# Streaming encoder step on eight cores: the sample stage of the attention rebuilt so that its outputs come out turned

## The chip, the cores and the metric

The kernel runs on the 8 cores of one Trainium2 chip, the same program on each. No core waits for another. The time is the device time of the slowest core in microseconds, and the median over runs is compared.

## What is computed

One layer of a streaming encoder for two groups of requests: a prompt of 2048 tokens with 16 meta tokens ahead, whose query tiles are shared out over the cores (two tiles of 128 a core), and eight sample streams of 16 new tokens on 1024 cached ones, one a core. Group A is sparse attention: 8 heads of 64 over one shared K/V head, each query restricted to its 256 best keys by an index score. Group B is differential attention: 4 heads, two maps each, values of 128 columns, then a norm per head.

```python
# group A
logits = einsum('bqhd,bqkd->bqhk', qa, k_sel) * DH_A ** -0.5 - slope * dist
o_a = softmax(logits) @ v_sel
# group B
p = softmax(logits_b, axis=-1)
a = p[:, :, 0] - lam * p[:, :, 1]
o_b = einsum('bhql,blhe->bqhe', a, vb)
# both
o_b = _rmsnorm(o_b, subln_g) * (1.0 - lam_init)
h = h + concat(o_a, o_b) @ w_o
```

Everything is fp32. Behind the attention come the output projection, a norm, a squared-ReLU MLP and a final norm.

## The kernel before

The program is five stages, each its own block with a barrier behind it: `project_values`, `project_keys`, `attend_sample`, `attend_prompt`, `feed_forward`. Order on an engine is the order written in the code of that engine; semaphores are the only other order. An fp32 matmul (not fp32r) is two instructions on PE, each with its weight load; a transpose is one. `fill` (L234) issues matmuls of no use, to keep PE active across waits.

`attend_sample` works on 128 rows, which are (head, token) for group A and (head, map, token) for group B, by 1040 keys. Group 0 in its code is B, group 1 is A. PE: `logits(0)` (4 heads by 3 banks, L1375), `logits(1)` (L1383 to L1388), both into the PSUM tile LG, so that A's wait for DVE to have taken B's. DVE `take(g)` moves logits to X[g] with the row maximum, ACT takes the exponential with the sum of the row. `apply(g)` turns X[g] by nine transposes of 128 keys in banks of four, four and one (L1400), ACT copies each bank to PT (L1463), and PE multiplies: PT is stationary and the values VS move, 512 columns for B and 64 for A (L1410), so the result has the 128 rows in partitions. DVE `output(g)` scales by the inverse sums and the factor of the map (1 or minus lambda) into blocks of a wide tile OW, cleared by POOL; a matmul with `join` adds the rows that belong to one token (L1435); for B ACT squares the heads (L1471), POOL raises to -0.5, DVE applies gain and factor (L1538); then the 16 rows by 1024 columns are turned back in two rounds of four transposes (L1442) and copied to OT (L1477), whose columns of the sample the feed forward reads.

SP loads, in this order: two heads of cached keys, all cached values (one load), the 16 new rows of values, the queries QA of the next stage (four loads), and, once B's logits are done, the table `dist_early` to DTn, where B's first two key heads lay. PE waits for the values behind its first four transposes.

In the gaps of this stage the choice of the 256 best keys for the prompt is finished. A halving is a count over all keys of a tile (2064 for `far`) and three small steps; ACT does seven, four ahead of the exponentials and three between its copies. `close` is eleven steps on DVE (q 0 to 10; q 3 a count, q 5, 8, 9, 10 passes over the keys, q 6 a scan). For the tile `near` they all run in the sample stage, the last of them needs DTn; for `far`, q 0 to 4 run there and the rest in `attend_prompt`, one in each turn g of DVE's loop (`FAR_EARLY`).

`attend_prompt` has 32 jobs (a head map by a tile), on PE: 5 fills, the logits of jobs 0 to 3, then `apply(g)`, in which the logits of job g + 4 stand between transposes and products. A bank of logits is free once DVE has taken the one before the last. DVE's turn g takes job g + 3 and finishes job g - 1; ACT takes the exponentials of two jobs ahead and copies transposed banks.

## Time and profile before

| | us |
|---|---|
| median of 3 runs | 784.03 (782.97 to 790.79) |
| the profiled execution, slowest core | 784.65 |
| its span, core 4 | 782.8 |
| spans of the other cores | 771.2 to 782.4 |
| sample stage on core 4, within its span | 327.5 to 368.3 |
| mean granted clock of PE, core 4 | 0.974 |

The page gives, for the slowest core, the busy time of each engine (PE 726.9 us, its weight loads PEld 683.1, DVE 512.4, ACT 459.5, POOL 125.9), the span in 40 slices, the chain of waits, and groups of instructions by line. All times in the sections below count from the start of the span. A slice is 19.6 us, so the sample stage fills the end of slice 17, slice 18 and most of slice 19. Fills count as busy.

### The profile page before, as it was taken

The numbers are of one execution on the slowest core, as the hardware profiler recorded it, in microseconds if no ns is written. First come the engines' busy times: TensorE is split into PE (matmuls) and PEld (weight loads), VectorE is DVE, ScalarE is ACT, GpSimd is POOL, SyncE is SP. The second block draws the span as 40 slices with busy tenths as digits, with TensorE's granted clock in tenths as the row PEclk, the third lists the DMA queues.
The fourth block names the chain that finished last, engine by engine and source line by source line (L and its number), as shares of the span: only waits on it lengthen the run. The fifth ranks groups of instructions, "written<-read, shape, count | busy, mean of one in ns | idle before, by whom it ended". The sixth has DMA issues, their size and how long they took to land. (4 is left out here: it accounts for less than half of the span.)

```text
span 782.8 us, 13246 instructions; the slowest of 8 cores (771.2 to 782.8 us)
## 1 busy us (share of the span) xinstructions
PE 726.9 (93%) x4918; PEld 683.1 (87%) x4918; DVE 512.4 (65%) x995; ACT 459.5 (59%) x838; POOL 125.9 (16%) x234
## 2 busy tenths in 40 slices
PE   5899999999869899898999999997899999999995
PEld 4688999999759899745899899997899999999995
DVE  3656888777769986644878733585657666554552
ACT  5635556597765699783556465765546555543430
POOL 0332222123317666200000000000000000000000
PEclk9999999999989999989999999998999999999998
DMA  8984476235185663480931200001855555555511
GB/s 261 295 294 144 149 241 188 103 127 185 57 216 157 179 176 95 120 228 5 254 108 27 56 2 28 2 1 53 275 165 162 180 170 175 179 183 165 183 60 58
DMA packets 47903, 111.65 MB, mean 143 GB/s; under 512 B 10432, under 2 KB 25088, under 8 KB 47200
## 3 DMA queue, kind: packets, MB, share of 16 engines
q1 hardware_dynamic: 45472, 103.03, 44.4%
q0 software_dynamic: 2368, 7.79, 2.6%
q8 instruction: 39, 0.64, 0.3%
q14 instruction: 24, 0.20, 0.1%
HBM read 96.26 MB, written 13.42 MB: 140 GB/s over the span
## 5 line engine op out<-in xcount | busy, mean ns | idle before, releaser
L633 PE MATMUL vacc<-vw_hi,vhi 128*128 128x352 f32 (+1 forms) x272 | 89.3, 328 | 1.9 <-DVE vz L849 1.9
L633 PE MATMUL vacc<-vw_lo,vhi 128*128 128x352 f32 (+1 forms) x272 | 88.2, 324 | 0.0
L633 PE MATMUL vacc<-vw_hi,vlo 128*128 128x352 f32 (+1 forms) x272 | 88.0, 324 | 0.0
L2175 DVE TENSOR_TENSOR fw_lo<-fw_raw,fw_hi 128x1024 fp32r<-128x1024 f32 x42 | 51.4, 1224 | 36.9 <-ACT fw_hi L2131 36.9
L2059 PE MATMUL facc<-fa_hi,fw_hi 128*128 128x272 f32 x256 | 74.4, 290 | 0.0
L2059 PE MATMUL facc<-fU_hi,fw_hi 128*128 128x272 f32 x256 | 74.2, 290 | 0.0
L2059 PE MATMUL facc<-fa_hi,fw_lo 128*128 128x272 f32 x256 | 74.1, 289 | 0.0
L2059 PE MATMUL facc<-fU_hi,fw_lo 128*128 128x272 f32 x256 | 74.1, 289 | 0.0
L2059 PE MATMUL facc<-fU_lo,fw_hi 128*128 128x272 f32 x256 | 73.7, 288 | 0.0
L2059 PE MATMUL facc<-fa_lo,fw_hi 128*128 128x272 f32 x256 | 73.7, 288 | 0.0
L1152 PE MATMUL kacc<-kx_hi,kw_hi 128*128 128x416 f32 x160 | 58.3, 364 | 10.7 <-DVE kw_lo L1212 6.4
L2131 ACT ACTIVATE fw_hi<-fw_raw 128x1024 fp32r<-128x1024 f32 x42 | 44.2, 1051 | 34.4 <-PE facc L2059 27.3
L1834 ACT ACTIVATE OT<-pTP 128x512 f32<-128x512 f32 (+1 forms) x64 | 33.8, 555 | 49.5 <-PE pTP L1740 49.1
L1755 PE MATMUL pPV<-pV,OT 128*128 128x64 f32 (+2 forms) x464 | 60.3, 273 | 0.3 <-ACT OT L1834 0.3
L1755 PEld LDWEIGHTS pPV<-pV,OT 128*128 128x128 f32 (+1 forms) x464 | 57.4, 191 | 1.8 <-issue 0.8
L1152 PE MATMUL kacc<-kx_hi,kw_lo 128*128 128x416 f32 x160 | 57.2, 358 | 0.0
L1152 PE MATMUL kacc<-kx_lo,kw_hi 128*128 128x416 f32 x160 | 56.7, 354 | 0.0
L1818 ACT ACTIVATE pX<-pX,pmx 128x1040 f32<-128x1040 f32 (+1 forms) x32 | 50.8, 1588 | 8.5 <-DVE pmx L1876 8.5
L633 PEld LDWEIGHTS vacc<-vw_hi,vhi 128*128 128x128 f32 (+1 forms) x272 | 50.4, 185 | 3.1 <-DVE vz L849 2.2
L2175 DVE TENSOR_TENSOR fw_lo<-S_all,fw_hi 128x1024 fp32r<-128x1024 f32 x29 | 35.4, 1224 | 24.0 <-ACT fw_hi L2131 23.9
L633 PEld LDWEIGHTS vacc<-vw_lo,vhi 128*128 128x128 f32 (+1 forms) x272 | 50.4, 185 | 0.8
L633 PEld LDWEIGHTS vacc<-vw_hi,vlo 128*128 128x128 f32 (+1 forms) x272 | 50.4, 185 | 0.8
(298 smaller groups left out, 1950.1 us busy)
## 6 DMA issues: line engine op xcount, KB each, us to landing
fw_raw<-w_blocks SPq DMA_DIRECT2D x42, 512.0 KB, 3.5
S_all<-w_blocks SPq DMA_DIRECT2D x30, 512.0 KB, 3.5
DTn<-x_groups SPq DMA_DIRECT2D x40, 208.0 KB, 4.0
vraw<-x_tiles SPq DMA_DIRECT2D x16, 512.0 KB, 4.3
vx_row<-x SPq DMA_DIRECT2D x16, 512.0 KB, 5.2
values<-vz POOLq DMA_DIRECT2D x16, 352.0 KB, 3.5
keys<-late SPq DMA_DIRECT2D x20, 208.0 KB, 2.3
pV<-values SPq DMA_DIRECT2D x4, 1024.0 KB, 15.7
```

The lines of the kernel that those rows point to most:

```text
L633: mm = pe.matmul(acc[u % 3][0:rows, 0:HALF_Z], xs[i % 2][:, c, 0:rows], ws[:, c, cols], start=(c == 0 and j == 0), stop=(c == DC - 1 and j ...
L1152: mm = pe.matmul(acc[s % 4][:, 0:TG], ws[:, b, c, :], xs[i % XR][:, :], start=(c == 0 and j == 0), stop=(c == DC - 1 and j == 2))
L1755: mm = pe.matmul(pv[:, 0:size], PTr[n % 3][0:rows, j - 4 * k, :], V[0:rows, j, a:a + size], start=(j == 0), stop=(j == nb[t] - 1))
L1818: act.activation(X[g % XB][:, 0:n_of[t]], X[g % XB][:, 0:n_of[t]], ACT.Exp, bias=mx[:, g % 4, k:k + 1], scale=-1.0, accum_out=sm[:, g % 4: ...
L1834: act.activation(PTr[n % 3][0:rows, 0:size, :], TP[bank_use[("p", n)] % 2][0:rows, 0:size, :], ACT.Copy).then_inc(s_pt, 1)
L2059: mm = pe.matmul(acc[u % ACC][:, 0:T], w[s % WR][:, c, :], a, start=first and i == 0, stop=last and i == 2)
L2131: act.activation(w_hi[s % WR][:, :, :], w_raw[s % RAW], ACT.Copy).then_inc(s_whi, 1)
L2175: dve.tensor_tensor(w_lo[s % WR][:, :, :], w_raw[s % RAW], w_hi[s % WR][:, :, :].bitcast(F32), ALU.subtract).then_inc(s_wlo, 1)
```

## The change

In `attend_sample` group A goes first (`ORDER`); its logits go to the tile TP, so that neither group waits for the other's bank. DVE multiplies A's exponentials by the inverse sums before they are turned. For B, the nine turns are no transposes but matmuls with X stationary and a moving tile JB of 64 columns: `join` (now 128 rows by (head, token)) times inverse sum times the map's factor. So division, minus lambda and the addition of the two maps happen within the turn. The products have the values stationary and the turned probabilities moving: for A one product a block, with A's 64 value columns loaded twice side by side and 128 columns moving; for B four a block, a head each, with 16 columns moving. Outputs have the channel in partitions, as OT wants it; ACT copies A's to OT, and B's stay in PSUM for the next stage, which there takes their squares, a sum over channels by a matmul with ones, the power on POOL, a spreading matmul, and writes OT. OW, both joins, O and both rounds of transposes back go. All fills in the stage go but the first six; the next stage has 3 in place of 5.

The load of the cached values becomes two, with A's columns twice. Of ACT's halvings, one stands ahead of the first exponential, three behind it, one at the end of the stage and the last in `attend_prompt`; one is DVE's now. All eleven close steps of `far` move to `attend_prompt`, spread over its turns 0 to 7 (`CLOSE_AT`). A column load of the gain, 128 by 4 B, is new there.

```diff
-FAR_EARLY = 5
+FAR_AT_START = 1
+FAR_BESIDE = 3
...
-        VS = sb("VS", [P, NB + 1, VCOLS])
+        VS = sb("VS", [P, NB + 1, DH + VCOLS])
...
+        TP_flat = TP[:, :, :].rearrange("p b c -> p (b c)")
+        ORDER = (1, 0)
...
-            sp.dma_start(VS[:, 0:NB, :], cache_v).then_inc(s_v, 16)
-            sp.dma_start(VS[0:Q, NB, :], z_out[PKEYS:ROWS, 2 * DH:ZCOLS]).then_inc(s_vn, 16)
+            for at, cols in ((DH, VCOLS), (0, DH)):
+                sp.dma_start(VS[:, 0:NB, at:at + cols], cache_v[:, :, 0:cols]).then_inc(s_v, 16)
+                sp.dma_start(VS[0:Q, NB, at:at + cols], z_out[PKEYS:ROWS, 2 * DH:2 * DH + cols]).then_inc(s_vn, 16)
             load_queries(sp, QA, qT, 0, 0, s_qa)
-            sp.wait_ge(s_qk, 1)
+            sp.wait_ge(s_qk, 2)
...
-                        if h == NK:
-                            fill(pe, TP[:, 2, :], KA, 4)
...
-                    fill(pe, TP[:, 2, :], KA, 4)
-                    pe.wait_ge(s_lx, 1)
-                    pe.wait_ge(s_dr, 2)
...
+                        if a == 0:
+                            pe.wait_ge(s_dr, 2)
+                        mm = pe.matmul(TP_flat[:, a:a + size], SPr[:, :], DAr[:, a:a + size], start=False, stop=True)
                 mm.then_inc(s_qk, 1)
...
+                        if g == 1:
+                            tr = pe.transpose(TP[0:rows, n % 3, (j % 4) * P:(j % 4 + 1) * P], keys, idn[:, :])
+                        else:
+                            tr = pe.matmul(TP[0:rows, n % 3, (j % 4) * JW:(j % 4 + 1) * JW], keys, JB[:, :],
+                                           start=True, stop=True)
                     tr.then_inc(s_tr, 1)
...
                         rows = min(P, SKEYS - j * P)
-                        v = VS[0:rows, j, DH:VCOLS] if g == 0 else VS[0:rows, j, 0:DH]
-                        mm = pe.matmul(PV[g][:, 0:VCOLS - DH if g == 0 else DH], PT[n % 3][0:rows, j % 4, :], v,
-                                       start=(j == 0), stop=(j == NB))
+                        if g == 1:
+                            mm = pe.matmul(PV[0][:, 0:P], VS[0:rows, j, 0:P], PT[n % 3][0:rows, j % 4, :], start=(j == 0), stop=(j == NB))
+                            continue
+                        for h in range(H_B):
+
+                            mm = pe.matmul(PV[1][:, h * Q:(h + 1) * Q], VS[0:rows, j, P + h * DV_B:P + (h + 1) * DV_B],
+                                           PT[n % 3][0:rows, j % 4, h * Q:(h + 1) * Q],
+                                           start=(j == 0 and h == 0), stop=(j == NB and h == H_B - 1))
...
+                turns(0)
+                if i == 0:
+                    pe.wait_ge(s_v, 32)
+                    pe.wait_ge(s_vn, 32)
                 for k in range(1, NG):
-                    transposes(k)
-                    if (g, k) == (0, 1):
-                        fill(pe, TP[:, 2, :], KA, 4)
+                    turns(k)
                     products(k - 1)
                 products(NG - 1)
 
-            fill(pe, TP[:, 2, :], KA, 6)
-            logits(0)
-            logits(1)
+            fill(pe, PV[1][:, :], KA, 6)
+            for g in ORDER:
+                logits(g)
             apply(0)
             apply(1)
...
-                pe.wait_ge(s_out, g + 1)
-                pe.matmul(JOINED[g], join[:, :], OW[g][:, :], start=True, stop=True).then_inc(s_join, 1)
...
+            def exponentials(i):
+
+                g = ORDER[i]
+                act.wait_ge(s_nm, i + 1)
                 act.activation(X[g][:, :], X[g][:, :], ACT.Exp, bias=nm[:, g:g + 1], scale=sl[:, 1 - g:2 - g],
                                accum_out=sm[:, g:g + 1]).then_inc(s_ex, 1)
+
+            lambda_exponentials(act, lv, s_lam)
+            left = iter(range(HALVINGS - FAR_LATE, HALVINGS - 3))
+            for _ in range(FAR_AT_START):
+                choice.halve_on_scalar(act, far_late, next(left))
+            exponentials(0)
+            for _ in range(FAR_BESIDE):
+                choice.halve_on_scalar(act, far_late, next(left))
             for n in range(2 * NG):
+                if n == NG:
+                    exponentials(1)
...
-                    choice.halve_on_scalar(act, far_late, HALVINGS - len(FAR_BESIDE) + FAR_BESIDE.index(n))
-            act.wait_ge(s_join, 1)
...
-                act.activation(OM[:, :], JOINED[0][:, h * DV_B:(h + 1) * DV_B], ACT.Square,
-                               accum_out=fs[0:Q, h:h + 1]).then_inc(s_fq, 1)
...
+                width = P if n < NG else JW
+                act.activation(PT[n % 3][0:rows, 0:len(blocks), 0:width],
+                               TP[0:rows, n % 3, 0:len(blocks) * width].rearrange("p (j q) -> p j q", q=width),
+                               ACT.Copy).then_inc(s_pt, 1)
...
+            for odd in range(2):
+                part = slice(odd * DH, (odd + 1) * DH)
+                act.activation(OT[part, 0:4, 2 * P:OWN],
+                               PV[0][part, 0:P].rearrange("p (c o q) -> p c o q", o=2, q=Q)[:, :, odd, :],
+                               ACT.Copy).then_inc(s_oa, 1)
+            choice.halve_on_scalar(act, far_late, HALVINGS - 2)
...
+            def divide_a():
+
+                dve.wait_ge(s_ex, 1)
+                dve.reciprocal(ri[:, 1:2], sm[:, 1:2]).then_inc(s_ri, 1)
+                dve.wait_ge(s_ri, 1)
+                dve.tensor_scalar(X[1][:, :], X[1][:, :], ri[:, 1:2], None, ALU.mult).then_inc(s_xn, 1)
+
+            def divide_and_join_b():
+
+                dve.wait_ge(s_ex, 2)
+                dve.reciprocal(ri[:, 0:1], sm[:, 0:1]).then_inc(s_ri, 1)
+                dve.wait_ge(s_ri, 2)
+                dve.wait_ge(s_rw, 1)
+                dve.tensor_scalar(JB[:, :], join, ri[:, 0:1], rw[:, :], ALU.mult, ALU.mult).then_inc(s_jb, 1)
 
...
             minus_lambda(dve, lv, s_lam)
-            close(near, range(8))
+            dve.wait_ge(s_lam, 5)
+            dve.scalar_tensor_tensor(rw[:, :], sl[:, 5:6], lv[:, 5:6], sl[:, 4:5], ALU.mult, ALU.add).then_inc(s_rw, 1)
+            close(near, range(4))
             take(0)
-            close(near, range(8, 10))
+            close(near, range(4, 5))
+            divide_a()
+            close(near, range(5, 10))
             take(1)
+            divide_and_join_b()
+            choice.halve_on_vector(dve, far_late, HALVINGS - 3)
             dve.wait_ge(s_dt, 16)
             close(near, range(10, CLOSE))
-            output(0)
-            close(far, range(3))
-            output(1)
-            dve.wait_ge(s_gb, 1)
-            dve.wait_ge(s_join, 1)
-            close(far, range(3, FAR_EARLY))
...
     free_semaphores(nc, ph.sems)
+    return PV[1]
...
+        CLOSE_AT = (range(0, 3), range(3, 4), range(4, 6), range(6, 7), range(7, 8), range(8, 9), range(9, 10),
+                    range(10, CLOSE))
+        far_late = choice.rows(2, S_all[:, FAR_AT:], DTf[:, :], None, X[3][:, n_of[0]:n_of[1]].bitcast(I8)[:, 0:n_of[1]])
+        turned = sample_heads[:, 0:JW]
+        stat, spread_out = sample_heads[0:JW, P:P + 1], sample_heads[:, 2 * P:2 * P + JW]
...
+            sp.dma_start(g_sample[:, :], sub_column).then_inc(s_gs, 16)
...
+            pool.memset(ones[:, :], 1.0).then_inc(s_half, 1)
+            pool.wait_ge(s_se, 1)
+            pool.tensor_tensor(fq[:, 1:2], fq[:, 0:1], half[0:JW, 0:1], ALU.pow).then_inc(s_sr, 1)
...
+                    if k == 0 and done == 1:
+                        pe.wait_ge(s_sc, 1)
...
-            fill(pe, PV[1][:, :], KA, 5)
+            fill(pe, PV[0][:, :], KA, 3)
             for g in range(AHEAD):
                 logits(g)
+            pe.wait_ge(s_half, 2)
+            pe.wait_ge(s_sq, 2)
+            pe.matmul(stat, SQ[:, :], ones[:, :], start=True, stop=True).then_inc(s_st, 1)
...
+                if g == 0:
+                    pe.wait_ge(s_sr, 1)
+                    pe.matmul(spread_out, fq[:, 1:2].to_broadcast([JW, P]), idn[0:JW, 0:JW], start=True,
+                              stop=True).then_inc(s_sp, 1)
...
+            act.activation(SQ[:, :], turned, ACT.Square).then_inc(s_sq, 1)
+            act.wait_ge(s_gs, 16)
+            act.activation(OG[:, :], turned, ACT.Copy, scale=g_sample[:, :]).then_inc(s_sq, 1)
             softmax(0)
             softmax(1)
+            choice.halve_on_scalar(act, far_late, HALVINGS - 1)
             lambda_exponentials(act, lv, s_lam)
...
+            dve.wait_ge(s_st, 1)
+            dve.tensor_scalar(fq[:, 0:1], stat, 1.0 / DV_B, EPS, ALU.mult, ALU.add).then_inc(s_se, 1)
...
-                if FAR_EARLY + g < CLOSE:
-                    choice.close(dve, far, FAR_EARLY + g)
+                if g == 0:
+                    dve.wait_ge(s_sp, 1)
+                    dve.wait_ge(s_sq, 2)
+                    dve.scalar_tensor_tensor(OT[:, 4:8, 2 * P:OWN], spread_out.rearrange("p (h q) -> p h q", q=DEC_SEQ),
+                                             1.0 - LAM_INIT, OG[:, :].rearrange("p (h q) -> p h q", q=DEC_SEQ),
+                                             ALU.mult, ALU.mult).then_inc(s_sc, 1)
+                for q in CLOSE_AT[g] if g < len(CLOSE_AT) else ():
+                    choice.close(dve, far, q)
...
```

## Rows read from the trace of the kernel before

**Rows 1.** Page, part 2, tenths busy and granted clock in 40 slices
```profile
...
PE   5899999999869899898999999997899999999995
...
PEclk9999999999989999989999999998999999999998
...
```

**Rows 2.** Windows, core 4: length, busy of PE, PEld, DVE, ACT, POOL, granted clock, DMA share, GB/s
```profile
...
327.50:368.30 40.80, 38.35 (x132) 21.01 (x133) 22.00 (x50) 27.41 (x50) 2.34 (x5) 0.92 0.47 124
343.50:344.00 0.50, 0.50 (x4) 0.50 (x4) 0.43 (x1) 0.00 (x0) 0.00 (x0) 0.50 1.03 211
397.00:414.00 17.00, 17.00 (x141) 16.30 (x141) 11.39 (x27) 10.20 (x21) 0.00 (x0) 1.00 0.28 63
...
```

**Rows 3.** Timeline, sample stage: start, length, engine, line, operation, count, idle before
```profile
...
329.05 3.95 PE L1375 MATMUL sLG<-DTn,QBs 128*128 128x512 f32 x12
...
329.20 0.43 SPq L1342 DMA_DIRECT2D sVS<-cache_v  x1
...
330.76 0.41 PEld L1375 LDWEIGHTS sLG<-DTn,QBs 128*128 128x128 f32 x3 [0.24 <-issue]
...
345.59 0.72 PEld L1400 LDWEIGHTS sTP<-idn,sX 128*128 128x128 f32 x4 [1.41 <-DMA sVS<-cache_v]
...
350.67 1.24 DVE L227 SCALAR_TENSOR_TENSOR S_all<-sD,DTn 128x1040 f32<-128x1040 int16 x1 [5.59 <-DMA DTn<-dist_early]
...
352.77 4.65 PE L1410 MATMUL sPV<-sVS,sPT 128*128 128x512 f32 x10
...
357.35 0.86 PEld L1400 LDWEIGHTS sTP<-idn,sX 128*128 128x128 f32 x8 [0.76 <-issue]
...
359.64 1.33 PEld L1410 LDWEIGHTS sPV<-sVS,sPT 128*128 128x128 f32 x10
...
365.46 0.32 PEld L1442 LDWEIGHTS sTP<-idn,sO 16*128 16x128 f32 x4 [0.45 <-ACT sO L1474]
...
367.84 0.96 PE L234 MATMUL sTP<-KA 128*128 128x512 f32 x3
...
```

**Rows 4.** Groups by line and shape, 327 to 372: busy in all, mean ns, idle before
```profile
...
L185 ACT ACTIVATE sfar_junk<-S_all,choice_v 128x2064 int8<-128x2064 f32 x7 | 14.0, 2007 | 0.1
L234 PE MATMUL sTP<-KA 128*128 128x512 f32 x34 | 10.8, 446 | 2.7 <-PEq L79 2.7
...
L1455 ACT ACTIVATE sX<-sX,snm,sl 128x1040 f32<-128x1040 f32 x2 | 2.5, 1248 | 3.5 <-DVE snm L1493 3.5
...
L196 ACT ACTIVATE choice_v<-choice_v,choice_widths 128x1 f32<-128x1 f32 x6 | 2.3, 387 | 0.2
...
L190 ACT ACTIVATE choice_v<-choice_v,choice_limits 128x1 f32<-128x1 f32 x6 | 1.8, 294 | 0.2
...
L1463 ACT ACTIVATE sPT<-sTP 16x128 f32<-16x128 f32 x2 | 0.5, 266 | 0.9 <-PE sTP L1400 0.8
...
```

**Rows 5.** DMA issues, 327 to 372: count, KB each, us to landing
```profile
...
pV<-values SPq DMA_DIRECT2D x1, 288.0 KB, 3.8
...
pidn<-ident SPq DMA_DIRECT2D x1, 64.0 KB, 2.1
...
```

**Rows 6.** Timeline, start of the prompt stage, columns as in rows 3
```profile
...
370.15 1.98 PE L234 MATMUL pPV<-KA 128*128 128x512 f32 x5 [1.35 <-PEq L79]
...
374.70 1.17 ACT L1818 ACTIVATE pX<-pX,pmx 128x1040 f32<-128x1040 f32 x1 [6.54 <-DVE pmx L1876]
...
378.28 0.20 ACT L1274 ACTIVATE plv<-plv 128x2 f32<-128x2 f32 x1 [0.64 <-DVE plv L1267]
...
379.03 0.70 DVE L1876 CUSTOM_DVE_ANT_0 pX<-pLG,S_all 128x520 f32<-128x520 f32 x1
...
382.91 0.69 DVE L1876 CUSTOM_DVE_ANT_0 pX<-pLG,S_all 128x520 f32<-128x520 f32 x1
...
384.64 4.45 DVE L219 TENSOR_TENSOR_SCAN DTn<-DTn 128x2064 int16<-128x2064 int16 x1
...
389.73 0.54 PEld L1720 LDWEIGHTS pLG<-KA,QA 128*128 128x128 f32 x4 [1.52 <-DVE pmx L1876]
...
```

More of the change, by code:

```diff
@@ L1289, in attend_sample @@
     NB = PAST // P
-    W = H_A * DH
     banks = [(0, 512), (512, 512), (PAST, Q)]
@@ L1304, in attend_sample @@
         PT = [sb(f"PT{i}", [P, 4, P]) for i in range(3)]
-        OW = [sb(f"OW{i}", [P, W]) for i in range(2)]
-        OM = sb("OM", [Q, DV_B])
-        O = sb("O", [Q, D_MODEL])
+        JB = sb("JB", [P, H_B * Q])
         LJ = sb("LJ", [P, 2 * DH])
         lv = sb("lv", [P, 8])
-        half = sb("half", [P, 4])
         mx, nm, sm, ri = (sb(n, [P, 2]) for n in ("mx", "nm", "sm", "ri"))
         rw = sb("rw", [P, 1])
-        fs = sb("fs", [P, 8])
         LG = ps("LG", [P, 3 * 512])
@@ L1330, in attend_sample @@
         far_junk = sb("far_junk", [P, SLOT_KEYS[1]], I8)
-        FAR_BESIDE = (0, 1, 2)
         far_late = choice.rows(2, S_all[:, FAR_AT:], DTf[:, :], None, far_junk[:, :])
-        far = choice.far_end(S_all, DTn, DTf)
         block = ctx.enter_context(nc.Block())
@@ L1350, in _ @@
                 sp.wait_ge(n, 16 * -(-(ROWS // TG * KBLK - i) // len(keys_sent)))
-        @block.gpsimd
-        def _(pool):
-            for i in range(2):
-                pool.memset(OW[i][:, :], 0.0).then_inc(s_zero, 1)
-            pool.memset(half[:, :], -0.5).then_inc(s_half, 1)
-            pool.wait_ge(s_half, 1)
-            pool.wait_ge(s_fq, H_B)
-            pool.tensor_scalar(fs[0:Q, 4:8], fs[0:Q, 0:4], 1.0 / DV_B, EPS, ALU.mult, ALU.add).then_inc(s_fe, 1)
-            pool.wait_ge(s_fe, 1)
-            pool.tensor_tensor(fs[0:Q, 4:8], fs[0:Q, 4:8], half[0:Q, :], ALU.pow).then_inc(s_fr, 1)
         @block.tensor
@@ L1428, in _ @@
+            for g in ORDER:
+                logits(g)
             apply(0)
             apply(1)
-            pe.wait_ge(s_lx, 2)
-            for g in range(2):
-                if g == 1:
-                    fill(pe, TP[:, 2, :], KA, 6)
-                pe.wait_ge(s_out, g + 1)
-                pe.matmul(JOINED[g], join[:, :], OW[g][:, :], start=True, stop=True).then_inc(s_join, 1)
-            for k, landed in ((0, s_oa), (1, s_fo)):
-                fill(pe, TP[:, 2, :], KA, 2 + 3 * k)
-                pe.wait_ge(landed, 1)
-                pe.wait_ge(s_pt, 2 * NG)
-                for j in range(4):
-                    c = 4 * k + j
-                    tr = pe.transpose(TP[:, k, j * Q:(j + 1) * Q], O[:, c * P:(c + 1) * P], idn[0:Q, 0:Q])
-                tr.then_inc(s_ft, 1)
@@ L1444, in _ @@
-            fill(pe, TP[:, 2, :], KA, 3)
         @block.scalar
@@ L1572, in applied @@
         return g % JOBS < H_A or g % 2 == 1
+    JW = H_B * DEC_SEQ
     with ExitStack() as ctx:
@@ L1594, in attend_prompt @@
         fs = sb("fs", [P, 8])
+        fq = sb("fq", [JW, 2])
+        ones = sb("ones", [P, 1])
+        g_sample = sb("g_sample", [P, 1])
+        SQ, OG = sb("SQ", [P, JW]), sb("OG", [P, JW])
         idn = sb("idn", [P, P])
@@ L2351 @@
     spread = (row[None, :] % DEC_SEQ == np.arange(DEC_SEQ)[:, None]).astype(np.float32)
+    head_token = row // (2 * DEC_SEQ) * DEC_SEQ + row % DEC_SEQ
+    joins = (head_token[:, None] == np.arange(H_B * DEC_SEQ)[None]).astype(np.float32)
     w_down = given["w_down"][0]
@@ L2361 @@
         "slopes": np.stack([slope_a, slope_b, -slope_a, -slope_b, 1 - odd, odd], 1).astype(np.float32),
-        "spread": spread, "join": plain(spread.T),
+        "spread": spread, "join": joins,
         "lambdas": every_partition(np.stack([given[n][0] for n in
                                              ("lambda_q1", "lambda_k1", "lambda_q2", "lambda_k2")])),
-        "sub_gain": every_partition(given["subln_g"][0]),
+        "sub_gain": every_partition(given["subln_g"][0]), "sub_column": by_partition(given["subln_g"][0]),
         "w_blocks": plain(np.concatenate([column_blocks(given["w_o"][0]), column_blocks(given["w_up"][0]), down_blocks])),
```

109 lines of the change are left out of this document (35 added, 74 removed).

## The prediction

> **What bounds the kernel now.** I read the 40 slices first [rows 1]: PE is 9 tenths busy or more nearly everywhere, so a stage is worth what it adds to PE's course, and the granted clock of the slices dips four times, one of them in slice 18, in the middle of the changed stage. Then the windows by stage [rows 2]: the sample stage (`attend_sample`) takes 327.5 to 368.3 us on core 4, with PE busy 38.35 of 40.8 us. That number deceives: the timeline [rows 3] shows that much of it is fills (L234, 34 instructions, 10.8 us [rows 4]) placed to bridge waits. So I looked for what the stage really waits for. On core 4 it is a transfer: the second four transposes start at 345.59, behind the landing of the cached values, issued at 329.20. From that landing to the first PE work of the next stage, at 370.15 [rows 6], everything is a chain: products of group B (9 products of 512 columns, two instructions each), group A, the two joins, two rounds of transposes back. The granted clock was 0.50 at 343.5, and 0.92 on the mean of the stage [rows 2].
>
> **The sum, sample stage, on core 4 of the profiled execution.** Order of PE now: 6 fills, group A logits, group B logits, transposes of A. The 4 heads of B take about 8.3 us (12 instructions in 3.95 [rows 3], twice, with their waits for the weights) and A, with six wide instructions, about 3.5. All this ends near 341, before the values are there, so its reordering gains nothing by itself, and the removed fills there only become idle time.
>
> Landing of the values. The load is cut in two: 1024 rows of 2304 B in place of 128 of 18 KB, and then another 1024 of 256 B (the 64 value columns of A twice). `turns(1)` waits for both. The nearest row for 256 B pieces is the next stage's load of V: 288 KB in 3.8 us to landing [rows 5], where a 64 KB load that is nothing but latency takes 2.1. So the copy adds about 2 us, between 0 (it fits between other packets) and 3.8. QA, DTn and what waits for them shift alike. I take 345.6 + 2.0 = 347.6. Meanwhile ACT has one halving ahead of the exponential and three behind it, each 2.01 + 0.19 + 0.29 + 0.39 us [rows 4], that is until about 344.5; its copy of the first bank is then just in time. DVE's five close steps and `take(1)` are over at 345.
>
> From there to the start of B: four transposes (0.72 us at the low clock [rows 3]), 4 products of A with 128 columns, 8 instructions. The trace has none of them; a 512 column instruction takes about 0.46 us (4.65 for 10 [rows 3]), a quarter is 0.11, and twice that at half clock: 1.7. One transpose 0.2. Then ACT copies the 16-row bank (0.27 [rows 4] and a gap of 0.1), and only behind this copy, in its queue, stands B's exponential, 1.25 + 0.19 [rows 4]. DVE inverts and scales the 128x64 join, two short operations that I put at 0.8 with their gaps. That is 5.1 us in which B waits for A: 352.7. This is the new wait; before, B's exponential was done while the values were in flight.
>
> B itself: 9 blocks of X times the join, 18 instructions of 64 columns, 0.11 each as the 64 column products of A have it (10 loads in 1.33 us, [rows 3]): 2.0. One copy that nothing hides: 0.45. Then 9 blocks by 4 heads, 36 products, 72 instructions of 16 columns. Their price is that of the weight load: three loads around the 16 column piece of the logits stand 0.11 apart (0.41 us for 3, the last lasts 0.19 [rows 3]); transposes out of 16 rows show 0.06 (4 in 0.32). I take 0.11, since those loads are of the same full 128 rows in fp32: 7.9 us, against 18 x 0.46 = 8.3 before for B at full clock. PE ends at 352.7 + 2.0 + 0.45 + 7.9 = 363.0 at full clock. But PE has stood still for six us ahead of 347.6. I let the low level last through the first 4 us of B, which costs 2.0: 365.0. Removed behind it: the four and eight DVE scalings of OW, two joins, four squares, the pow on POOL (1 us), two rounds of transposes and their copies, all of which lay behind B's and A's products, up to 368.8 [rows 3]. The step from the last fill's end (367.84 + 0.96) to 370.15 is 1.3 us, and stays. So the next stage begins at 366.3 instead of 370.15: -3.8.
>
> ACT's two 64-partition copies and its halving (2.9) run beside B's last products; DVE's own halving (about 2.9) and the last close step of `near`, which needs DTn (landed at 350.7, now about 353), end near 358. Without that cover they would cost up to 2 us.
>
> **The prompt stage.** Two fills less: -0.8 (5 take 1.98 [rows 6]). ACT's last count of the far rows, 2.2 us, stands behind `softmax(1)` and ahead of the lambda exponential, which ran at 378.28 [rows 6]; it comes to about 379.1. DVE's `minus_lambda` and, behind it, the mean of squares and `take(3)` wait for it: 379.03 becomes 380.2. The logits of job 4 stand in PE's queue ahead of the products of job 0 and wait for that take, so PE is 1.2 late. Next, DVE waits in g = 0 for the spread matmul, which stands behind PE's whole `apply(0)`: `take(4)` begins near 385.6 instead of 382.91. To this come close steps 0 to 4 (the count of step 3 alone over 2 us, as ACT's [rows 4]), which DVE did before in the sample stage, beside PE. The 4.45 us scan, which already held PE for 1.52 us at 389.73 [rows 6], moves two jobs later, where it holds PE again. Following the jobs one by one (397 to 414 holds four: PE 4.3 us each, DVE 11.39 in all with two close steps of some 2.3, so 1.7 to 2 and a close step each), I get PE 3.0 us behind after the fifth job, with the saved fills counted. PE was busy 17.00 of 17.00 us from 397 to 414 [rows 2], so nothing takes this back. Bounds: below -0.8 (all hidden), above +5 (2.9 us of close steps and 2.7 of lateness, less the fills).
>
> SQ, OG and the load of the gain (128 x 4 B, a 2.1 us latency, issued second) lie before `softmax(0)`, which started at 374.70, 4.6 us into the stage [rows 6]; hidden, by about 1 us.
>
> Sum: -3.8 + 3.0 = -0.8. The profiled execution took 784.65 (span 782.8 and 1.85 around it), so 783.85; the median is 0.6 below the profiled one, so **783.2 us**.
>
> **A rule to set against it.** The load of the values is cut into shorter rows; [rows 5] put 256 B rows at about 2 us. The Trainium skill, "DMA: Bandwidth & Descriptors", section "Specifications", asks for transfers of 512 B or more for line rate and says that shorter ones cost a read-modify-write; whether it applies to reads into SBUF no row here tells. By it the copy would be at the dear end, 3.8 us instead of 2.0, and the sum 785.0.
>
> **The rivals.**
> *Forecast, 0.50:* 783.2; own range 780.5 to 786.
> *The clock stays at its low level through B, 0.20.* For: it fell at 343.5 although PE had fills and products [rows 2], PE now stands still for about six us, all fills between are gone, and B's products have only 16 columns. Against: 64 column products with transposes and logits between kept it at 1.00 from 397 to 414 [rows 2]. Price: a transpose went from 0.11 (8 loads in 0.86) to 0.18 (4 in 0.72, the last lasting 0.19 [rows 3]) and a wide instruction to twice its time, so each of 90 instructions costs 0.07 to 0.11 more, 6.3 to 9.9, of which 2.0 is in the sum: 788 to 791, taken as 789.5. It turns the sum to a loss as soon as about 8 to 11 instructions more than I counted run slow (0.8 by 0.07 to 0.11). This is the rival of the other sign. The Trainium skill, "TensorE: Matmul & The Clock Gate", section "What's actually happening", names the idle state as the one at 1.2 GHz and activity as what lifts it; by that the wait ahead of B is paid twice, and the time is this rival's.
> *The prompt stage hides what it gets, 0.20.* DVE had 5.6 us free from 397 to 414, PE's queue is four jobs deep. Then the prompt term is about 0 or -0.8 and the time is 779.5 to 780.5. Against: the waits of PE's logits for DVE just at this place [rows 6].
> *Narrow products are cheap, 0.10:* 0.06 each in place of 0.11 gives 3.6 us: 779.6.
>
> **How the numbers follow.** A measurement of this kernel can tell about 1%, 7.8 us, from no change. Below 776.2 needs the two cheap rivals together and an early landing: 0.06. Above 791.9 needs the low clock at its dear end and a late landing or a late prompt stage: 0.08. Within 1%: 0.86. The 8 in 10 range reaches to the cheap rivals with a little on top, 778, and over most of the clock rival, 790.
>
> **What would show it.** In the changed profile: the landing of the second part of the values 2 us later than the first could have; B's exponential starting right behind the copy of A's third bank and about 5 us of thin PE work; 72 loads spaced 0.11; granted clock 0.50 from about 345 into B's products and 1.00 before their end; the sample stage shorter by about 4 us on cores 2 and 4; in the prompt stage `take(4)` some 2.7 us later in relation to the stage's start, and the scan holding PE in job 4. If the values land early on the slowest core, or if DVE's wait for the spread matmul is covered, I am too high; if the clock stays low, too low.

## The result, and the profile after

The changed kernel takes 788.43 us on the median (786.13 to 802.04, 20 runs) beside 784.37 (780.74 to 790.79) for the kernel before: ratio 1.005, 95% interval 1.004 to 1.0061. That is slower by half a per cent; I had forecast 783.2. Some executions of every kernel here run longer at a lower clock on one half of the chip or on both; the ratios leave them out. The two profiled executions, 784.65 and 788.81, differ by as much as the medians do, so the traces can be used to see where the time went. First the cores of the changed kernel, then parts 1 and 2 of its page.

```profile
core 0: 781.5 us, clock 0.955
core 1: 787.0 us, clock 0.953
...
core 3: 779.9 us, clock 0.963
core 4: 777.1 us, clock 0.966
```

```profile
PE 730.5 (93%) x4943; PEld 696.5 (88%) x4943; DVE 510.8 (65%) x986; ACT 455.9 (58%) x827; POOL 124.4 (16%) x231
...
PE   5899999999879989989999999997899999999995
...
PEclk9899999999989998985989999999899999999997
```

In the line of the granted clock slice 18 is at 8, slice 19 at 5 and slice 21 at 8, where the page of before had one dip near the sample stage, in slice 18 [rows 1]. (Slices 16 and 29 hold stretches at 0.81, of which more below.) The mean clock is 0.953 to 0.966 on the eight cores; before, core 4 had 0.974. So I cut each core's span at the first instruction of the sample stage (ACT's conversion of SP), at POOL's first memset of the prompt stage, and at that of the feed-forward stage. The means over the eight cores of one profiled execution each, in us (the kernels E1 to E11 are those of the next section):

| kernel | ratio to before (95%) | sample | prompt | feed-forward |
|---|---|---|---|---|
| before | | 41.3 | 172.1 | 237.8 |
| changed | 1.0050 (1.0040 to 1.0061) | 40.3 | 176.6 | 239.2 |
| E1 fills in the waits | 1.0053 (1.0031 to 1.0075) | 41.4 | 175.5 | 238.2 |
| E2 and between B's blocks | 1.0078 (1.0059 to 1.0098) | 42.1 | 177.6 | 237.6 |
| E3 closes back | 1.0071 (1.0050 to 1.0092) | 41.1 | 178.6 | 238.2 |
| E6 before, no fills | 1.0061 (1.0039 to 1.0084) | 43.0 | 174.3 | 238.5 |
| E7 wide products | 1.0007 (0.9987 to 1.0027) | 36.9 | 176.2 | 238.4 |
| E8 spread matmul early | 1.0042 (1.0016 to 1.0068) | 40.8 | 175.6 | 238.5 |
| E4 closes back, spread early | 1.0023 (1.0009 to 1.0036) | 40.9 | 174.8 | 238.3 |
| E9 = E7 + E4 | 0.9970 (0.9949 to 0.9991) | 36.7 | 173.3 | 238.0 |
| E10 = E9 with fills | 0.9985 (0.9961 to 1.0009) | 38.5 | 173.6 | 238.0 |
| E11 values loaded once | | 41.0 | 175.5 | 238.0 |

The sample stage gave 1.0 where I had 3.8. On cores 2 and 4, which I had named, it gave 2.8 and 2.1. The prompt stage lost 4.5 where I had 3.0. The feed-forward stage is 1.4 longer, in code that did not change. In this one execution the granted clock has a third level, 0.81, on all eight cores: early in the feed-forward stage for 4.3 to 15.1 us, 10.9 on the mean, and on six of them once more ahead of the sample stage. No other profiled execution of this document has it. Core 1 ahead of the sample stage, then core 0 in the feed-forward stage (start:end, length, PE busy with its instructions, granted clock, DMA share, GB/s):

```profile
300.40:315.30 14.90, 14.90 (x72) 0.81 0.34 102
...
557.70:572.60 14.90, 14.90 (x109) 0.81 0.72 211
```

A busy PE loses 0.19 of such a stretch, so I estimate up to 2.0 us of the stage on the mean of the cores. That is enough for the 1.4.

The windows of the sample stage and of the start of the prompt stage (start:end, length, PE busy with its instructions, granted clock, DMA share, GB/s), core 1 of the changed kernel:

```profile
326.20:366.90 40.70, 36.76 (x156) 0.73 0.52 131
...
349.00:351.00 2.00, 2.00 (x18) 1.00 0.01 2
351.00:353.00 2.00, 2.00 (x15) 0.68 0.04 8
353.00:355.00 2.00, 2.00 (x11) 0.50 0.00 0
...
357.20:366.00 8.80, 8.80 (x41) 0.50 0.00 0
366.90:372.90 6.00, 5.97 (x23) 0.56 0.68 146
```

Before, the stage had 0.92 on its mean [rows 2]; now it has 0.73. From 353 on PE is busy without a gap, at 0.50, that is at 1.2 GHz, until the stage is over, and 0.56 is the mean of the first six us of the next. The timeline of the same core shows what runs there:

```profile
340.69 0.64 PE L1390 MATMUL sTP<-idn,sX 128*128 128x128 f32 x4
...
344.30 0.42 PEld L1390 LDWEIGHTS sTP<-idn,sX 128*128 128x128 f32 x4 [3.22 <-DMA sVS<-cache_v]
...
344.80 1.84 PE L1402 MATMUL sPV<-sPT,sVS 128*128 128x128 f32 x8
...
346.89 0.27 ACT L1453 ACTIVATE sPT<-sTP 16x128 f32<-16x128 f32 x1 [1.29 <-PE sTP L1390]
347.06 1.24 ACT L1434 ACTIVATE sX<-sX,snm,sl 128x1040 f32<-128x1040 f32 x1
...
348.62 0.32 DVE L1493 TENSOR_SCALAR sJB<-joins,sri,srw 128x64 f32<-128x64 f32 x1
...
348.99 2.00 PE L1392 MATMUL sTP<-sJB,sX 128*128 128x64 f32 x16
...
350.77 6.10 PEld L1406 LDWEIGHTS sPV<-sPT,sVS 128*128 128x128 f32 x32
...
357.23 8.72 PEld L1406 LDWEIGHTS sPV<-sPT,sVS 128*128 128x128 f32 x40 [0.20 <-issue]
...
357.93 2.02 ACT L186 ACTIVATE sfar_junk<-S_all,choice_v 128x2064 int8<-128x2064 f32 x1
```

Up to 351 it goes as written down ahead: B's exponential (347.06) behind the copy of A's third bank (346.89), JB, and B under way (348.99) 4.7 us after the values have landed (344.30), where I had 5.1; 16 of the turns in 2.00 us. Then come the 36 narrow products, 72 instructions. The last 40 loads stand 0.22 apart (8.72 by 40); I had 0.11. ACT's last halving is done at 360.8 and PE alone sets the end, at 366.

On core 1 the clock was at 1.00 when the narrow products began, and on cores 0, 5 and 7 as well; there it fell 0.8 to 2.9 us later. On cores 2, 3, 4 and 6 it had fallen before them, by 0.2 to 6.1 us, and then stayed low under them until the stage was over. Core 6 is the plainest of these; its narrow products begin at 350.89:

```profile
345.00:350.80 5.80, 5.80 (x27) 0.50 0.39 95
350.90:366.90 16.00, 16.00 (x75) 0.50 0.01 1
```

In the prompt stage, core 1 again; it starts at 366.89:

```profile
376.35 0.19 ACT L1275 ACTIVATE plv<-plv 128x2 f32<-128x2 f32 x1
...
377.21 0.70 DVE L1878 CUSTOM_DVE_ANT_0 pX<-pLG,S_all 128x520 f32<-128x520 f32 x1
...
377.97 0.54 PEld L1709 LDWEIGHTS pLG<-KA,QA 128*128 128x128 f32 x4 [1.42 <-DVE pmx L1878]
...
381.47 0.43 PE L1802 MATMUL sPV<-pidn,pfq 64*128 64x64 f32 x2
...
381.94 0.23 DVE L1977 SCALAR_TENSOR_TENSOR OT<-sPV,pOG 128x64 f32<-128x64 f32 x1 [3.03 <-PE sPV L1802]
...
382.63 0.70 DVE L1878 CUSTOM_DVE_ANT_0 pX<-pLG,S_all 128x520 f32<-128x520 f32 x1
...
384.36 2.35 DVE L214 TENSOR_SCALAR_CACHE_REDUCE DTn<-S_all,choice_v 128x2064 int16<-128x2064 f32 x1
...
392.61 4.45 DVE L220 TENSOR_TENSOR_SCAN DTn<-DTn 128x2064 int16<-128x2064 int16 x1
397.77 0.54 PEld L1709 LDWEIGHTS pLG<-K,pQB 128*128 128x128 f32 x4 [1.62 <-issue]
```

From the stage's first fill, `take(3)` comes after 10.3 us (8.9 before, [rows 6]) and `take(4)` after 15.7 (12.8 before): 1.4 and 2.9 later. DVE waited 3.03 us for the spread matmul, and the scan holds PE in job 4. All of this I had. What I had not is a low stretch behind that stall, 6.8 us at 0.50 from 399.5 on (the window from 396 to 404 has a clock of 0.72). The prompt stage is 175.1 to 175.6 us on the five cores without such a stretch and 178.7 on the three that have it (1, 5 and 7). The stall itself, 1.41 us of idle PE, is on all eight cores, so it alone does not decide.

### The profile page after: what moved, and what is told of

It reads as the page before. It is cut to its first block and busy times, and to the rows that moved or that the text cites. A ratio compares the mean times of both kernels' runs of the same rounds, so it can differ in the third digit from the quotient of the medians.

```text
span 787.0 us, 13273 instructions; the slowest of 8 cores (777.1 to 787.0 us)
## 1 busy us (share of the span) xinstructions
PE 730.5 (93%) x4943; PEld 696.5 (88%) x4943; DVE 510.8 (65%) x986; ACT 455.9 (58%) x827; POOL 124.4 (16%) x231
## 5 line engine op out<-in xcount | busy, mean ns | idle before, releaser
L1153 PE MATMUL kacc<-kx_hi,kw_lo 128*128 128x416 f32 x160 | 58.8, 367 | 0.0
L1153 PE MATMUL kacc<-kx_lo,kw_hi 128*128 128x416 f32 x160 | 58.4, 365 | 0.0
```

What stands on the lines that cost most here:

```text
L1153: mm = pe.matmul(acc[s % 4][:, 0:TG], ws[:, b, c, :], xs[i % XR][:, :], start=(c == 0 and j == 0), stop=(c == DC - 1 and j == 2))
```

## The experiments

Two theories for the sample stage. **Narrow:** the products of 16 columns do not hold the clock, whatever came before. **Wait:** PE's standing still ahead of B let the clock fall, and with the fills back it would stay up. For the prompt stage: **lateness** (the spread matmul, `take(3)`, the close steps, as forecast) against **the low clock** that the sample stage hands on.

**E1, fills in the waits.** The changed kernel, with 6 fills between A's products and B's turns and 12 ahead of the wait for the values:

```diff
+                    fill(pe, PV[1][:, :], KA, 6)     # ahead of B's turns
+                    fill(pe, PV[1][:, :], KA, 12)    # ahead of the wait for the values
```

> The changed kernel with 12 fills put back while PE waits for the values and 6 while it waits for the join, none between products. Theory N (the 16 column products do not hold the clock, whatever stands before them): granted clock 1.00 up to the first products of B, then 0.50 from some us into them, as now; the 72 loads still mostly 0.22 apart; sample stage within 1 us of the changed kernel's 40.3 (mean of the cores), time as the changed kernel, 1.005 of before. Rival F (the removed fills are what costs the clock): clock 1.00 through B, 72 loads 0.11 apart, B's products 8 us instead of 15, stage some 34 us, time about 6 us less, 0.997 of before.

No gain: 1.0053. Windows of core 1:

```profile
342.00:352.00 10.00, 10.00 (x65) 1.00 0.61 143
352.10:354.10 2.00, 2.00 (x19) 0.92 0.00 0
354.10:356.10 2.00, 2.00 (x11) 0.50 0.00 0
...
358.00:366.60 8.60, 8.60 (x41) 0.50 0.00 0
```

For 10 us ahead of B's products PE is busy throughout at clock 1.00, on fills, turns and A's products; the narrow products begin at 352.1; from the third window on the clock is 0.50, with PE busy 2.00 of 2.00 us. It is so on all eight cores: 1.00 when the narrow products begin, 0.50 from 1.6 to 3.0 us later. The count in brackets is the price: 19 instructions in 2 us, 0.105 each, at a clock of 0.92, which is my 0.11. Then 41 in 8.60 us, 0.21. "Wait" falls as the whole account: without the waits the clock comes down all the same.

**E2, also a fill ahead of each block of B** (one `fill(pe, LG[:, 0:512], KA, 1)` in the loop over blocks, nine in all).

> As the one before, and one fill (512 columns) ahead of each of the nine blocks of B's products, into a free bank. Theory N: nine fills are wide enough work to hold the clock: they cost 9 x 0.22 = 2.0 us, the 72 loads are 0.11 apart, 7.9 us, so B's products take 10 instead of 15; the stage is 5 us shorter than the changed kernel's, the clock is 1.00 at its end, and the time about 0.999 of before. If even this does not hold the clock (a third of the time is wide work, the rest narrow), the fills cost 9 x 0.43 = 3.9 us on top: 1.010 of before. Rival F: no better than the run with fills in the waits alone, by 2 us worse.

1.0078, sample stage 42.1 (40.2 to 41.7 on seven cores, 46.7 on one). The clock fell all the same, on all eight cores. One fill for every eight narrow instructions put the fall off, to 4.8 to 5.1 us behind the first of them on seven cores and 2.7 on one, but did not prevent it. B's products with their fills take 15.2 to 15.4 us on seven cores, beside 13.3 to 14.6 in E1, so the fills cost more than they earned.

**E3, closes back:** close steps 0 to 4 of `far` and the halving of the prompt stage run in the sample stage again, as before, with ACT's last two halvings behind its copy of B's second bank; the spread matmul stays behind job 0.

> The changed kernel with the choice's work moved back: ACT does its last two halvings in the sample stage behind the copy of B's second bank, where it waits anyway, DVE does close steps 0 to 4 of the far rows there at the end, and the prompt stage has neither the halving nor more than one close step a turn. Theory P (the prompt stage's 4.6 us are DVE's added work and the halving ahead of lambda): prompt stage from 176.6 (mean) to about 173.5 to 174 (the wait for the spread matmul stays, about 1.5), no low clock inside it, sample stage unchanged: 3 us less, 1.001 of before. Rival C (the prompt stage loses by starting at the low clock after narrow products): prompt stage stays above 175.5 on every core, 1.004 or more of before.

A miss: the prompt stage got longer, 178.6 from 176.6. That is where rival C had it, but the timeline of core 2, the best of the eight (176.1), shows more than a low clock at the start:

```profile
381.43 0.23 DVE L1980 SCALAR_TENSOR_TENSOR OT<-sPV,pOG 128x64 f32<-128x64 f32 x1 [2.68 <-PE sPV L1806]
...
384.60 0.54 PEld L1713 LDWEIGHTS pLG<-KA,QA 128*128 128x128 f32 x4 [2.42 <-DVE pmx L1881]
...
385.57 4.45 DVE L221 TENSOR_TENSOR_SCAN DTn<-DTn 128x2064 int16<-128x2064 int16 x1
390.67 0.54 PEld L1713 LDWEIGHTS pLG<-KA,QA 128*128 128x128 f32 x4 [1.86 <-DVE pmx L1881]
```

Without the small closes in between, the wait for the spread matmul, close step 5 (2.36) and the scan (4.45) stand in a row on DVE, and PE stops twice, for 2.42 and 1.86 us. On the seven other cores the clock is at 0.50 for 6.8 or 17.1 us from about 17 us into the stage. In E8 the spread matmul is moved, and only that; in E4 both are done.

**E8, spread matmul early:** it stands ahead of `apply(0)` on PE, and the mean of squares ahead of the lambda work on DVE.

```diff
+            pe.wait_ge(s_sr, 1)
+            pe.matmul(spread_out, fq[:, 1:2].to_broadcast([JW, P]), idn[0:JW, 0:JW], ...).then_inc(s_sp, 1)
             for g in range(NG):
```

> The changed kernel, with one thing moved in the prompt stage: the spread matmul of the sample heads stands ahead of the products of job 0 on TensorE, and VectorE's mean of squares ahead of its lambda work, so that VectorE's scaling of the heads (which waited 3.03 us for that matmul) finds it done. Theory 'the wait for the spread matmul is part of the +3.0 to +4.6 us of the prompt stage': take(4) begins 2.5 to 3 us earlier after the stage's start (about +13, as in the kernel before), the prompt stage is 1.5 to 3 us shorter (172.5 to 174 on cores without a low patch), total 785.5 to 787. Rival 'only the close steps count (five of them beside TensorE before, now in this stage)': VectorE has the same work in all, TensorE meets the same 4.45 us scan and the stage stays at 175 to 176 on those cores, total 788 to 789. TensorE itself may wait for GpSimd's pow ahead of job 0: then the stage loses up to 1 us at its head.

DVE's scaling no longer waits. The prompt stage is 174.0 to 174.4 on cores 0 to 2 (175.1 to 175.6 on the changed kernel's five cores without the stretch), so the wait was worth about 1.2; on the other five it is 175.3 to 178.5. The stage came out at or a little above the dear end of what was expected, and the total (1.0042) is not told apart from the changed kernel. The rival's half of it holds as well: on core 1 the scan starts at 393.10, 24.2 us into the stage (25.7 in the changed kernel), and still holds PE, for 0.96 us.

**E4, both.**

> Both parts of the prompt stage put back to the kernel before: the five close steps of the far rows and the two late halvings run in the sample stage again, and the spread matmul stands early as in the run before this one. The narrow products of B stay. Theory 'wait for the spread matmul, lateness of take(3) and five close steps are the whole of the prompt stage's loss, and the low-clock patches at 396 to 406 follow from TensorE's stalls there': the prompt stage is 171.5 to 173.5 us on all cores (before: 171.3 to 172.8) without patches, the sample stage 41 as in the run with the closes back, total 784 to 786. Rival 'the low clock carried over from the sample stage costs the prompt stage by itself': it stays at 174.5 to 176 with 0.50 in its first 6 us, total 787 to 789.

The prompt stage is 173.8 to 174.9 on seven cores and 176.9 on one; total 1.0023. Better than E3 by the wait alone, better than E8 by the closes alone, but above the 171.5 to 173.5 expected: neither theory is whole. Its first 3.0 to 5.2 us run at 0.50, and six of the eight cores have another low stretch some 10 us into the stage. What that costs, E9 shows, which differs from E4 in the code of the sample stage only.

**E6, the kernel before without 28 of the 34 fills of its sample stage** (its first six kept).

> The kernel before without the fills of the sample stage but the first six (28 of 34 removed). Theory N: the wide products (512 columns) bring the clock back to 1.00 within the first third of B, as before; where fills only bridged waits nothing is lost, and the stage is between 1 us shorter and 1 us longer than 41.3: 0.999 to 1.001 of before. Rival F: the clock stays at 0.50 over half of the stage, as in the changed kernel (mean 0.73 against 0.93), B's products of 512 columns take up to 16 us instead of 9.4, and the time is 4 us or more longer: 1.005 or more.

1.0061: the fills of the kernel before earn 1.6 us in its sample stage and 2.2 behind it. Without them its clock falls 13 to 16 us into the stage, in the wait for the values, comes back during B's wide products (22.5 to 27 us into the stage), and falls again between the joins. So behind waits the clock fell here, and under wide products it came back. Under the narrow ones it did not come back in any kernel here.

**E7, wide products for B.** Everything of the changed kernel stays (A first, join while turning, late norm), but the turned probabilities are stationary again and 512 value columns move; one copy and four short products pick each head's columns out:

```diff
-                        for h in range(H_B):
-                            mm = pe.matmul(PV[1][:, h * Q:(h + 1) * Q], VS[...head h...], PT[...16 columns...], ...)
+                        mm = pe.matmul(PV[1][0:JW, :], PT[n % 3][0:rows, j % 4, 0:JW],
+                                       VS[0:rows, j, P:P + H_B * DV_B], start=(j == 0), stop=(j == NB))
...
+            pe.wait_ge(s_o, 1)
+            for h in range(H_B):
+                pe.matmul(PV[1][:, h * Q:(h + 1) * Q], X[1][0:JW, h * DV_B:(h + 1) * DV_B],
+                          idn[0:JW, h * Q:(h + 1) * Q], start=True, stop=True)
```

> The changed kernel, with B's 36 products of 16 columns (72 instructions) put back to 9 wide ones: the turned, joined probabilities are stationary (64 columns) and the 512 value columns move (18 instructions, as before), then one copy of 64x512 to SBUF on ScalarE and 4 short products that pick each head's 16 columns out turned. ScalarE's two copies of A's heads and its halving are moved ahead of its last copy of B. All else is the changed kernel, the fills too. Theory 'narrow products do not hold TensorE's clock': 8 of the 18 wide instructions at the low level at most, then 1.00, so B's products take 8.3 to 10 us in place of 15, the copy and the picks cost 1.5, the sample stage is shorter by 4 to 5 us (about 36), the prompt stage starts at clock 1.00 and loses its low stretch at its head (another 0 to 2 us), total 782 to 785. Rival 'the level is set by the long wait ahead of B, whatever comes behind it': the wide instructions run at 0.92 each, B's products take 15 to 16.6 and the total is 788 to 791. Rival 'the low level is only slower weight loads and the stage's end is set elsewhere': the sample stage stays within 1 us of 40.3.

Sample stage 36.9, as expected. The prompt stage gained only 0.4 (176.2): seven cores have 3.4 us at 0.50 near its start, and four have 6.8 us at 0.50 somewhere between 12 and 39 us into it. Core 4, timeline and windows:

```profile
347.92 2.00 PE L1393 MATMUL sTP<-sJB,sX 128*128 128x64 f32 x16 [0.84 <-DVE sJB L1498]
...
349.85 5.29 PE L1405 MATMUL sPV<-sVS,sPT 128*64 128x512 f32 x8
...
355.29 4.64 PE L1405 MATMUL sPV<-sVS,sPT 128*64 128x512 f32 x10
...
359.97 0.59 ACT L1467 ACTIVATE sX<-sPV 64x512 f32<-64x512 f32 x1 [4.36 <-PE sPV L1405]
...
360.62 1.06 PE L1425 MATMUL sPV<-idn,sX 64*128 64x16 f32 x8 [0.68 <-ACT sX L1467]
```

```profile
349.80:351.80 2.00, 2.00 (x5) 0.50 0.03 8
351.80:359.80 8.00, 8.00 (x19) 0.91 0.00 0
```

The clock is low when B starts, as on that core of the changed kernel, and under the wide products it comes back: 8 in 5.29 us, then 10 in 4.64. From B's first product to the last, the copy and picks included, it is 11.8 us (349.85 to 361.68), against 15.3 (350.77 to 366.06) for 72 narrow ones. ACT's copies and halving stood elsewhere too, but in the changed kernel they ended 5 us ahead of PE, so they can't have set its end.

**E9, E7 and E4 together.** Five closes and both late halvings in the sample stage, beside the wide products.

> The two parts that gained, together: B's products wide with a copy and four short picks behind them (sample stage 36.9 us on the mean of the cores when done alone), and the prompt stage as in the kernel before (five close steps and both late halvings in the sample stage, beside B's wide products; the spread matmul ahead of job 0; prompt stage 174.8 when done with the narrow products). Theory 'the two losses are separate and add': sample stage 37 to 38, prompt stage 173 to 174.5 since it starts at clock 1.00 but for some 4 us, total 781 to 784, below the kernel before. Rival 'the low clock moves on to wherever TensorE next waits, so that part of the gain goes again': prompt stage 175 to 176.5, total 785 to 787.

Ratio 0.997 (0.9949 to 0.9991): faster than the kernel before by 0.3%, and so than the changed one. Sample stage 36.7; prompt stage 173.3, 173.0 to 173.9 on all cores, without a low stretch behind its head. The two losses were separate, and mending both gives at least their sum. The wide products fix 1.5 us of the prompt stage too (174.8 in E4), though nothing in that stage's code differs between the two. The two cores of E4 that have no stretch 10 us in are at 173.8, so about 0.5 of this lies at the stage's head and 1.0 in that stretch.

**E10, E9 with 19 more fills** in PE's waits.

> The run before this one, with 19 more fills: 4 ahead of the wait for the values, 4 between A's turns and products, 4 ahead of B's turns, 1 ahead of B's first products, 4 ahead of the picks, and 5 in place of 3 at the start of the prompt stage. All bridge waits of TensorE that are there anyway; B's products are wide here, where in the earlier run with fills they were narrow. Theory 'fills hold the clock through waits if what follows them is wide': no 0.50 stretch from B's turns to the end of the sample stage and none at the head of the prompt stage; B's wide products take 4.6 per ten instead of 5.3 per eight, the picks run at full clock; the sample stage is 0.5 to 1.5 us shorter, the prompt stage 1 us, total 1 to 2 us below that run. Rival 'fills cost as much as they hold': the total is within 1 us of that run, or above it.

Half and half. The clock is at 1.00 under B's products on all eight cores. E1 and E2 also have fills in the waits ahead, and the same turns, but narrow products behind them, and there it fell on all eight. So it is the stream of narrow products. What in it matters, the 16 moving columns, or the weight loads, four times as many and 128 columns wide instead of 64, no run separates. Core 0 never leaves 1.00 from B's turns to 30 us into the prompt stage, whose length is 172.8 on five cores (0.5 below the mean of E9), and B's first 8 wide instructions take 3.65 us, not 5.3. But the fills aren't free: the sample stage is 37.0 to 40.8, mean 38.5, since groups of four fills, 1.2 us each on core 0, stand at places where PE waits for 1.50, 0.84 and 0.68 us on core 4 of E7, and four more stand ahead of the values. No better than E9.

**E11, the values loaded once** (A's odd heads read other columns, so that part of the computation is changed).

> The changed kernel with the cached values loaded once, in rows of 2304 B as before, and not A's 64 columns a second time; the matmuls are the same in number and shape, but the odd heads of A read other columns, so that this part of the computation is changed. It prices the second load of 1024 rows of 256 B. Prediction's step: the values land 2.0 us earlier (bounds 0 and 3.8) after the stage's start and TensorE's A products begin as much earlier, the sample stage is 1 to 2 us shorter. Rival 'the load fits between other packets': landing and stage within 0.5 us of the changed kernel (18.1 us after the start on core 1, stage 40.3 on the mean), total unchanged.

Its total is too scattered for a ratio (four runs, 786.24 to 853.5); the trace answers the question. The last of the values lands 15.2 us after the stage's start on the mean of the cores, 17.5 in the changed kernel: the second load costs 2.3 us, 2.0 was forecast. The cores range from 13.3 to 17.2 and from 15.1 to 19.1, so this price is rough. And the stage is no shorter (41.0). One line of core 3 of E11 says why; all eight cores have its like:

```profile
343.86 0.97 PEld L1401 LDWEIGHTS sPV<-sPT,sVS 128*128 128x128 f32 x8 [1.73 <-ACT sPT L1452]
```

PE now waits for ACT's copy of A's first bank, which stands behind the three halvings. In the changed kernel six cores wait at this place for the values and two for ACT. A's products begin 18.7 us after the stage's start there and 19.2 in E11, on the mean of the cores.

## Why the prediction was wrong, step by step

- **Landing of the values, +2.0:** 1.9 later than before on the mean of the cores (17.5 us after the stage's start and 15.6), 2.3 by E11: within my bounds of 0 and 3.8. But I had put it on top of core 4 of before, where PE went on 18.1 us after the start, behind a landing later than on any other core; on core 1 of the changed kernel it went on at 18.1 too, 2.0 before my time. And the load itself costs the stage nothing, since ACT's halvings would hold A's products to nearly the same moment. The Trainium skill, "DMA: Bandwidth & Descriptors", "Specifications", asks for transfers of at least 512 B for line rate. The 2.3 is less than the 3.8 that I took for that rule, and no run here tells what part of it the row length makes.
- **Thin stretch ahead of B, 5.1** (its terms as written add up to 5.2): in place and of the kind foretold, 4.7 on core 1. From there to B's first product it is 1.8 (forecast 2.45), and from its last to the next stage 0.8 (forecast 1.3).
- **The step that failed: "I let the low level last through the first 4 us of B", +2.0.** I took the low clock for a debt of the wait, to be paid off once PE was busy again; the 4 us had no row behind them. The low clock did not end in B on any core. On four cores, the slowest (core 1) among them, it was at 1.00 when the narrow products began and fell under them; on the other four it had fallen ahead of them, as I had it, but then stayed low to the end of the stage and 3.4 to 6.2 us into the next. E1 takes the wait away, and the clock falls under the narrow products on all eight cores; E7 shows that with 512 moving columns in the same place it comes back. The 72 loads came to 15.3 us instead of 7.9 + 2.0, that is 5.4 more. With the three small terms above, from landing to the next stage it was 22.6 us on core 1 (4.7 + 1.8 + 15.3 + 0.8) where I had 18.7, 3.9 more; the landing 2.0 ahead of my time takes off half, and core 1's stage is 40.7 us where I had 38.8. I had worked on core 4 of before, with a stage of 42.6, while the mean stage was 41.3, so that on the mean 1.0 was saved. The rival "the clock stays at its low level through B" (0.20, 788 to 791) was the case in the sample stage, and near in size (72 by 0.11 is 7.9 more; 15.3 instead of 7.9 is 7.4), though I had spoken for it with the wait as well. That the total of 788.43 lies in its range, and at the edge of my own 8 in 10 range, is in part luck: the early landing took 2.0 off, and the prompt stage and the feed-forward stage put 1.5 and 1.4 on, none of which the rival had. My argument against it, that 64 columns with logits and transposes between kept 1.00, did not carry over to 16 columns alone.
- The Trainium skill, "TensorE: Matmul & The Clock Gate", "What's actually happening", says that the gate follows how busy the engine has been. This trace has PE busy 8.80 of 8.80 us at 0.50, so by what the profile counts as busy it does not agree; the measurement decides.
- **Prompt stage, +3.0:** `take(3)` at +10.3 (forecast +10.1) and `take(4)` 2.9 later (2.7); the scan held PE in job 4. The cores without a low stretch are at 175.1 to 175.6, 3.3 above the mean of before. E8 prices the spread wait at about 1.2. The missing 1.2 to 1.3 of the mean 4.5 is the low stretch from 399.5 on, on three cores, some 3.4 us each. This was in no part of my sum. It begins some 2 us behind the stall, but the five other cores, and all eight of E11, have the same stall without it, so what starts it stays open.
- **Feed-forward, 0:** 1.4 more in the changed kernel, 0.2 less to 0.7 more than before in the ten others of the table. Nothing in its code differs. The stretches at 0.81, which only this execution has, are enough for it (up to 2.0 by the estimate above); what brought them about no run shows.

Sum by stages: -1.0 + 4.5 + 1.4 = +4.9 on the mean of the cores, with the stages ahead of them 0.2 shorter, beside +4.2 between the profiled executions and +4.1 between the medians.

## What to carry to other kernels

Before trading wide products with a small stationary tile for narrow ones with a large one, price them at the low clock: with 16 moving columns each cost a weight load of 0.22 us here, not 0.11, for all but the first few us. Work ahead of them and a fill in between put that off (E1, E2), but did not prevent it. Where outputs must come out turned, keep the wide product and turn its result (one copy and four short products, 1.7 us here). And put a small matmul that another engine waits for ahead of the large job in PE's queue: that alone was worth about 1.2 us of the prompt stage in E8.

## What the runs showed of the hardware that I had not expected

- The granted clock fell to 0.50 under a stream of fp32 matmuls with PE busy in full, while B's 72 narrow instructions ran: on all eight cores of E1 and E2, and on four of the changed kernel. On its other four it was at 0.50 already and stayed there for 16.0 us of the same stream.
- It came back to 1.00 under products of 512 columns in the same place, with the same waits ahead of them (E7, on all seven cores on which it had fallen).
- Behind a sample stage that ended at 0.50 the next stage took 1.5 us more (E4 against E9), about 1.0 of it not at the seam but in a stretch some 10 us in, which E9 doesn't have. That the one brings the other is not shown: E10 ends its stage at 1.00 and has such a stretch on one core.
- The clock stood at 0.81, between its two levels, for 4.3 to 15.1 us on all eight cores of one execution, and in no other profiled here.
